# Hybrid decoder layer on 8 cores: whole first loads, half the raw buffers, a longer weight ring in the feed-forward part, and a three-part down sum

## The edit

- The first weight chunk and the first rows are loaded whole instead of in halves. Four chunks go first; the others wait until the low part of the first chunk is made, and the second block of rows (chunk `x 1`) now goes ahead of the rope tables. 44 instead of 22 transposes run on PE at the start. The turning of k1 is put behind the index keys.
- Of the raw buffers of the later stages, the eight in the room of the keys (RAW2) are gone: 4 + 4 are left. The room holds four more ring slots (10 in all) from the chunk `wo 2` on.
- GpSimd makes the lows of the first five gate/up chunks instead of two, and ACT makes the highs of more of them before it turns to x1.
- The gate/up sums take turns in three banks instead of four. The down sums stand in three banks, 512 + 256 + 256 wide, and the last additions and statistics follow in those three pieces.

```diff
--- before.py
+++ after.py
@@ -64,10 +64,11 @@
 ]
-RAW0, RAW1, RAW2, RAW3, RAW4 = 4, 4, 8, 4, 2
-RING = 6
-
-WARM_START, WARM_NORM = 22, 24
+RAW0, RAW1, RAW3, RAW4 = 4, 4, 4, 2
+RING, RING_FFN = 6, 10
+
+WARM_START, WARM_NORM = 44, 24
+AHEAD, POOL_GU = 5, 5
@@ -97,17 +98,22 @@
 FIRST_GU = AT["gu", 0]
+FIRST_FAR = AT["wo", 2]
 EXTRA1 = AT["c", 2]
-EXTRA2 = FIRST_GU + 2
 EARLY = {("k", 3): 0, ("x", 1): 1, ("x", 2): 2, ("ki", 0): 3, ("x", 3): 4, ("x", 4): 5}
-HALVED = [("k", 0), ("x", 0)]
...
     slots, before, last = {}, {}, {}
+    start = IN_RING.index(FIRST_FAR)
+    wrap = (start - 2) % RING
+    order = list(range(RING, RING_FFN)) + [(wrap + n) % RING for n in range(RING)]
     for n, c in enumerate(IN_RING):
-        s = n if n < RING else (n - 2) % RING
+        if c >= FIRST_FAR:
+            s = order[(n - start) % RING_FFN]
+        else:
+            s = n if n < RING else (n - 2) % RING
         slots[c], before[c] = s, last.get(s)
@@ -122,12 +128,10 @@
             free = list(range(RAW0, RAW0 + RAW1)) + free
-        if c == EXTRA2:
-            free = list(range(RAW0 + RAW1, RAW0 + RAW1 + RAW2)) + free
         if NAMES[c][0] == "b":
-            s = RAW0 + RAW1 + RAW2 + NAMES[c][1]
+            s = RAW0 + RAW1 + NAMES[c][1]
         elif NAMES[c] in EARLY:
-            s = RAW0 + RAW1 + RAW2 + EARLY[NAMES[c]]
+            s = RAW0 + RAW1 + EARLY[NAMES[c]]
         else:
@@ -146,7 +150,7 @@
         return c >= AT["q", 2] and i % 2 == 1
-    return c < AT["wo", 2] or c in (FIRST_GU, FIRST_GU + 1)
+    return c < AT["wo", 2] or FIRST_GU <= c < FIRST_GU + POOL_GU
@@ -180,9 +184,9 @@
     for j in range(NGU):
-        after.setdefault(min(AT["gu", 4 * j + 3] + RING - 1, NCH - 1), []).append(("hidden", j))
+        after.setdefault(min(AT["gu", 4 * j + 3] + AHEAD, NCH - 1), []).append(("hidden", j))
         ahead = AT["gu", 4 * j + 5] if j + 1 < NGU else AT["dn", 2 * j]
-        after.setdefault(min(ahead + RING - 1, NCH - 1), []).append(("turned", j))
+        after.setdefault(min(ahead + AHEAD, NCH - 1), []).append(("turned", j))
     order = []
@@ -227,6 +231,8 @@
         w_lo = [at(f"w_lo{n}", W + RINGB * n + RINGB // 2, [P, QI_CHUNK], F32R) for n in range(RING)]
+        w_hi += [at(f"w_hi{RING + n}", KH + 8 * KB * n, [P, CHUNK], F32R) for n in range(RING_FFN - RING)]
+        w_lo += [at(f"w_lo{RING + n}", KH + 8 * KB * n + 4 * KB, [P, CHUNK], F32R) for n in range(RING_FFN - RING)]
         k_hl = at("k_hl", KH, [P, NB, HEADS, P], F32R)
@@ -298,7 +304,6 @@
         raw_b = [at(f"raw_b{n}", V + 4 * KB * n, [P, CHUNK], F32) for n in range(RAW3)]
-        raw += [at(f"raw{RAW0 + RAW1 + n}", KH + 4 * KB * n, [P, CHUNK], F32) for n in range(RAW2)]
         raw += raw_b
@@ -327,7 +332,6 @@
         w_loaded = [sem(f"w_loaded{s}") for s in range(len(raw))]
-        half_loaded = {name: sem(f"half_loaded_{name[0]}") for name in HALVED}
         first_high, first_low = sem("first_high"), sem("first_low")
@@ -412,19 +416,16 @@
         def take_high(act, c):
-            if NAMES[c] in HALVED:
-                act.wait_ge(half_loaded[NAMES[c]], 16)
-            else:
-                act.wait_ge(w_loaded[RAW_SLOT[c]], 16 * RAW_TURN[c])
+            act.wait_ge(w_loaded[RAW_SLOT[c]], 16 * RAW_TURN[c])
             if c in RING_SLOT:
...
                     released(act, RING_BEFORE[c])
+                elif c >= FIRST_FAR:
+                    act.wait_ge(s_ready, HEADS)
             high, low, whole = *parts(c), raw_of(c)
...
                 act.activation(first, whole_first, ACT.Copy).then_inc(first_high, 1)
-            if NAMES[c] in HALVED:
-                act.wait_ge(w_loaded[RAW_SLOT[c]], 16 * RAW_TURN[c])
             act.activation(high, whole, ACT.Copy).then_inc(w_high, 1)
@@ -448,7 +449,11 @@
         def gate_bank(j):
-            return 4 + (j + 2) % 4
+            return 4 + (j + 2) % 3
+
+        def down_tile(n):
+            bank = {0: 0, 512: 1, 512 + PW: 7}[n.start]
+            return ps[:, bank, 0:n.stop - n.start]
@@ -489,9 +494,7 @@
                 elif RAW_BEFORE[c] is None:
-                    if c >= EXTRA2:
-                        sp.wait_ge(s_ready, HEADS)
-                    elif c >= EXTRA1:
+                    if c >= EXTRA1:
                         sp.wait_ge(proj_ready, UNIT["v3"] + 1)
@@ -510,20 +513,15 @@
-            def load_half(name, src, half):
-                c, n = AT[name], slice(half * CHUNK // 2, (half + 1) * CHUNK // 2)
-                done = w_loaded[RAW_SLOT[c]] if half else half_loaded[name]
-                sp.dma_start(raw[RAW_SLOT[c]][:, n], src[:, n]).then_inc(done, 16)
-
-            for half in range(2):
-                load_half(("k", 0), wstream[W_ROW[AT["k", 0]]], half)
-                load_half(("x", 0), xs[0], half)
-            for c in range(AT["k", 1], AT["x", 1]):
+            for c in range(AT["k", 3]):
+                load(c)
+            low_made(sp, AT["k", 0])
+            for c in range(AT["k", 3], AT["x", 2]):
                 load(c)
...
             sp.dma_start(rope_mine[:], rope_own).then_inc(rope_loaded, 16)
-            for c in range(AT["x", 1], AT["q", 0]):
+            for c in range(AT["x", 2], AT["q", 0]):
                 load(c)
@@ -690,14 +688,13 @@
             index_keys(0)
-            project("k2", {12: turns["k0"]})
+            project("k2", {14: turns["k0"]})
             index_keys(1)
-            turn("k1")
             index_keys(2)
             index_keys(3)
-            project("qi", {12: turns["k2"]})
+            project("qi", {6: turns["k1"], 20: turns["k2"]})
             project("k3")
-            project("k4", {9: turns["qi"]})
+            project("k4", {8: turns["qi"]})
             project("k5", {8: turns["k3"], 9: dot[0:2], 12: dot[2:3], 15: dot[3:4], 18: dot[4:5], 21: dot[5:6]})
@@ -829,8 +826,8 @@
                 dst = ps[:, gate_bank(j), :]
-                if j >= 4:
-                    pe.wait_ge(hid_done, j - 3)
+                if j >= 3:
+                    pe.wait_ge(hid_done, j - 2)
                 for k in range(KT):
@@ -850,12 +847,11 @@
                 last = j == NGU - 1
-                halves = (slice(0, 512), slice(512, DM))
-                for i, n in [(i, n) for n in halves for i in range(2)] if last else [(i, n) for i in range(2) for n in halves]:
+                for i, n in [(i, n) for n in ENDS for i in range(2)] if last else [(i, n) for i in range(2) for n in ENDS]:
                     c = AT["dn", 2 * j + i]
...
                     hi, lo = parts(c)
-                    mm = three(ps[:, n.start // 512, :], (hid_hi[j % 2][:, i, :], hid_lo[j % 2][:, i, :]), (hi[:, n], lo[:, n]),
+                    mm = three(down_tile(n), (hid_hi[j % 2][:, i, :], hid_lo[j % 2][:, i, :]), (hi[:, n], lo[:, n]),
                                j == 0 and i == 0, last and i == 1)
@@ -954,20 +950,19 @@
             turned_high("k0")
-            highs(AT["qi", 0])
+            highs(AT["qi", 1])
             copy_out("k2")
-            highs(AT["qi", 1])
-            turned_high("k1")
             highs(AT["q", 0])
...
             act.activation(ki_part[:], KI[upper, :], ACT.Copy).then_inc(ki_part_out, 1)
+            turned_high("k1")
             turned_high("k2")
...
             copy_out("k3")
+            turned_high("qi")
             highs(AT["q", 2])
-            turned_high("qi")
             copy_out("k4")
@@ -1018,15 +1013,15 @@
                                        ).then_inc(conv_hi, 1)
-            highs(AT["wo", 3])
+            highs(FIRST_GU + 3)
             act.wait_ge(o_turned, 1)
...
             act.activation(o_square[:], o_row[:], ACT.Square, accum_out=o_ssq).then_inc(o_squared, 1)
-            highs(FIRST_GU + 2)
+            highs(FIRST_GU + 4)
             act.activation(spare, eps_col, ACT.Silu)
-            highs(FIRST_GU + 5)
+            highs(FIRST_GU + 6)
             for p in range(PIECES):
@@ -1047,7 +1042,7 @@
                 if what == "chunk":
-                    if n >= FIRST_GU + 5:
+                    if n >= FIRST_GU + 6:
                         take_high(act, n)
@@ -1122,9 +1117,10 @@
             root(c_rs, c_ms).then_inc(conv_rooted, 1)
+            lows(FIRST_GU + 2)
             pool.wait_ge(o_mean, 1)
             root(o_rs, o_ms).then_inc(o_rooted, 1)
-            lows(FIRST_GU + 2)
+            lows(FIRST_GU + POOL_GU)
             pool.wait_ge(var_ready, 1)
@@ -1181,15 +1177,14 @@
             key_low("k0")
-            lows(AT["qi", 1])
-            key_low("k1")
             lows(AT["q", 0])
             rotate_index_keys()
+            key_low("k1")
             key_low("k2")
...
             dve.tensor_tensor(ki_hl[upper, :], ki_raw[:], ki_hl[lower, :].bitcast(F32), ALU.subtract).then_inc(ki_low, 1)
+            query_low("qi", qi_hi, qi_lo)
             lows(AT["q", 2])
-            query_low("qi", qi_hi, qi_lo)
             dve.wait_ge(causal_loaded, 16)
@@ -1363,11 +1358,10 @@
             dve.wait_ge(x1_scaled, 1)
```

(9 more changed lines are left out.)

## The program it belongs to

```python
proj = x @ w_in                                  # q, k, v, qi, ki, wi, gate_b, gate_c, h
q, k, qi, ki = rope(q), rope(k), rope(qi), rope(ki)
score = sum_h(wi * relu(qi . ki))                # causal; the 256 best keys of each query are kept
attn = softmax(q . k_sel / 8) @ v_sel
conv = gate_b * causal_dwconv3(gate_c * h)
mix = concat(rms_norm(attn), rms_norm(conv))
x = layer_norm(alpha * x + mix @ w_out)
gate, up = split(x @ w_gate_up, 2)               # 1024 x 5632
x = layer_norm(alpha * x + (silu(gate) * up) @ w_down)   # 2816 x 1024
```

## The kernel as it stood

| | us |
|---|---|
| time, median of 3 | 326.87 (326.28 to 327.32) |
| the profiled execution's own time | 326.46 |
| its span on the slowest core | 324.7 (cores: 319.7 to 324.7) |
| PE busy | 293.3 (90%) |
| DVE busy | 255.5 (79%) |
| ACT busy | 174.2 (54%) |
| POOL (GpSimd) busy | 101.6 (31%) |
| moved by DMA | 63.79 MB, 196 GB/s on average |

### Profiler output for the unedited kernel

How to read it: one execution, slowest core, us unless ns; L and a number is a source line. 1 busy time by engine, 2 the same in 40 slices (tenths; PEclk the granted TensorE clock), 3 DMA queues, 4 the chain that set the end, 5 groups by cost and what they waited for, 6 DMA issues and landing times.

```text
span 324.7 us, 4171 instructions; the slowest of 8 cores (319.7 to 324.7 us)
## 1 busy us (share of the span) xinstructions
PE 293.3 (90%) x1516; PEld 244.3 (75%) x1516; DVE 255.5 (79%) x364; ACT 174.2 (54%) x235; POOL 101.6 (31%) x86
## 2 busy tenths in 40 slices
PE   5699989999854799999999999997999999999991
PEld 5478978778642578888899999875888888888770
DVE  0658979689999945989994553787999999987866
ACT  2656665474762042043224662845878778776730
POOL 0059828916787282000614930330000000000001
PEclk9599999999997899999999999997999999999996
DMA  5994782302930471180418006999999999999901
GB/s 111 343 318 164 197 235 79 116 3 83 299 137 0 153 248 53 19 306 2 111 55 333 22 15 245 250 285 336 344 339 338 300 309 342 340 336 309 312 7 65
DMA packets 18468, 63.79 MB, mean 196 GB/s; under 512 B 2320, under 2 KB 2576, under 8 KB 18448
## 3 DMA queue, kind: packets, MB, share of 16 engines
q1 hardware_dynamic: 18448, 63.53, 60.4%
HBM read 63.00 MB, written 0.52 MB: 196 GB/s over the span
## 4 chain that ended last, share of the span: by engine, by line
PE 56%; DMA 17%; DVE 17%; ACT 4%; issue 2%; SPq 2%; DVEq 0%; POOL 0%; ACTq 0%
PE banks L606 21%; DMA raw<-wstream 12%; PE banks L559 6%; PE banks L561 6%; PE banks L560 6%; DVE w_lo L437 6%; PE banks L659 4%; PE banks L752 4%; DMA raw_b<-xs 4%; DVE mask L1203 3%; PE banks L742 2%; DMA raw<-wqi 2%; DVE x_lo L437 2%; ACT w_hi L428 2%; DVE k_hl L1166 1%
## 5 line engine op out<-in xcount | busy, mean ns | idle before, releaser
L428 ACT ACTIVATE w_hi<-raw 128x1024 fp32r<-128x1024 f32 (+2 forms) x87 | 89.8, 1043 | 37.4 <-DMA raw<-wstream 16.7
L437 DVE TENSOR_TENSOR w_lo<-raw,w_hi 128x1024 fp32r<-128x1024 f32 (+2 forms) x76 | 92.4, 1234 | 17.4 <-ACT w_hi L428 16.5
L606 PE MATMUL banks<-w_hi,x_hi 128*128 128x512 f32 x128 | 52.2, 408 | 8.4 <-DVE x_lo L435 5.7
L606 PE MATMUL banks<-w_hi,x_lo 128*128 128x512 f32 x128 | 51.4, 401 | 0.0
L606 PE MATMUL banks<-w_lo,x_hi 128*128 128x512 f32 x128 | 51.1, 399 | 0.0
L437 POOL TENSOR_TENSOR w_lo<-raw,w_hi 128x1024 fp32r<-128x1024 f32 x11 | 26.6, 2427 | 45.0 <-ACT w_hi L428 45.0
L1203 DVE TENSOR_SCALAR_CACHE_REDUCE mask<-scores,small 128x1024 bf16<-128x1024 f32 x31 | 39.6, 1278 | 0.9
L1082 POOL TENSOR_TENSOR small<-small 128x1 f32<-128x1 f32 x4 | 2.8, 707 | 116.5 <-DVE small L1299 101.0
L559 PE MATMUL banks<-w_hi,x_hi 128*128 128x512 f32 x88 | 36.2, 411 | 2.3 <-DVE w_lo L437 2.2
L606 PEld LDWEIGHTS banks<-w_hi,x_hi 128*128 128x128 f32 x128 | 24.6, 192 | 15.1 <-DVE x_lo L435 6.3
L561 PE MATMUL banks<-w_hi,x_lo 128*128 128x512 f32 x88 | 35.4, 403 | 0.0
(11 more groups left out here) (179 smaller groups left out, 566.5 us busy)
## 6 DMA issues: line engine op xcount, KB each, us to landing
raw<-wstream SPq DMA_DIRECT2D x92, 512.0 KB, 15.2
raw_b<-wstream SPq DMA_DIRECT2D x5, 512.0 KB, 9.3
raw<-wqi SPq DMA_DIRECT2D x4, 520.0 KB, 5.5
gains<-norms SPq DMA_DIRECT2D x4, 512.0 KB, 8.0
raw<-xs SPq DMA_DIRECT2D x3, 512.0 KB, 15.4
raw_b<-xs SPq DMA_DIRECT2D x2, 512.0 KB, 12.1
raw_s<-xs SPq DMA_DIRECT2D x2, 512.0 KB, 14.7
conv_x<-conv_in SPq DMA_DIRECT2D x1, 520.0 KB, 6.0
```

Of the source, the lines that this page charges most:

```text
L428: act.activation(high, whole, ACT.Copy).then_inc(w_high, 1)
L437: engine.tensor_tensor(low, whole, high.bitcast(F32), ALU.subtract).then_inc(done, 1)
L606: mm = pe.matmul(dst, row, part, start=first, stop=last)
```

## Forecast, written ahead of the run

The feed-forward part was taken as bound by PE, DMA and DVE close behind. Of 4.4 us there 3 were kept, plus 2 at the start: 327 less 5, given as about 321.5 us, between 317.0 and 326.0.

## On the chip

The kernel now needs 1.5% more time.

The changed kernel takes 331.88 us (331.17 to 332.42) against 327.01 us (326.28 to 327.32): slower by 1.5%, ratio 1.0151 with a 95% interval of 1.0122 to 1.0180.

A forecast was written before the change was run, and what follows sets the result against it.

The forecast's parts named there:

- eight raw buffers fewer cost little: Feed-forward loads: losing eight raw buffers costs little by itself; earlier gu2 and gu3 make up for transfers stopping near 216.
- the idle stretch near 180 to 190 us: Before the feed-forward part: nothing is transferred there; gu2 and gu3, no longer waiting for the logits, would fill it.
- the strongest way to a slower kernel: Buffers held during x1, transfers stop some 6 us, DMA ends last, start wins nothing: about 329 us; slower 0.10.
- bound by PE, with DMA close behind: Feed-forward part, from 217 us to the end: PE almost without a gap sets the time, DMA and DVE close behind.
- The wait of 2.15 us: Feed-forward start: PE waits until 222.96 for the third gate/up chunk's low; five lows on GpSimd end it, 2.15 us.
- the slow stretch: Soon after that wait: eight multiplies 0.43 us apart instead of 0.23, lower clock; most likely goes too, another 1.6 us.
- some shorter waits near the end: Near 302 and 311 us: DVE, rid of three lows of 1.22 us each, may end waits of some 0.7 us.
- The start: Second key projection's rows, ahead of the rope tables, land up to 3 us earlier; 2 us taken, all reaching the search.
- The tail and the narrow multiplies: Kernel end and down part: the tail brings nothing; narrow multiplies at 0.118 us, half of 0.233, cost PE about nothing.

## Review

### Why the prediction was wrong

**The main cause.** The change is slower (331.88 us against 327.01) because eight raw buffers, instead of sixteen, cannot carry the transfers over the time in which DVE makes x1. A load waits for a free raw buffer, a buffer is freed by its low part, and DVE makes no low until the last piece of x1 is out. In the changed kernel no load was issued for 7.9 us on the slowest core (217.4 to 225.2; up to 9.5 us on others), the queue held 4 to 7 chunks when that began, and it ran dry or nearly so: over 5 us DMA moved 119 GB/s on that core, where it moved 333 before. The feed-forward part ends with the transfers at this clock, so what was lost was never made up: the part took 103.3 us instead of 99.0. Its last down multiply came 7.6 us after the last chunk had landed, on every core. Two runs show the cause in both directions, timed beside the kernel before and the changed kernel. With five more raw buffers and everything else of the change kept, the ratio to the kernel before fell from 1.0144 to 1.0005, some 4.5 us, and the feed-forward part from 102.5 to 97.0 us. With the eight buffers taken from the kernel before and nothing else changed, the ratio was 1.0258 and that part took 106.5 us.

**The step that failed: "eight raw buffers fewer cost little".** The prediction saw that transfers would stop near 216 us, and let the earlier loads of two chunks in the idle stretch near 180 to 190 us pay for it. The earlier loads did come, and just before the feed-forward part both kernels had moved the same (9.8 against 9.5 MB since 50 us earlier). That was the stock of chunks at the start of the stage. The stop came after it, and it was not paid for: 10 us on, the changed kernel was 1.0 MB behind, 20 us on 1.45 MB, or 4.4 us. What waits in the queue counts as well as what has come: the kernel before had no load issued for about as long (214.5 to 222.8), but 10 to 12 chunks were in the queue on its cores when that began, and the last of them landed 7 to 10 us after the next load was issued. In the changed kernel it was from 1.6 us after that issue to 3.7 us ahead of it, and a new chunk takes some 5 us to land (issued at 225.2, landed at 230.7). The prediction named this as the strongest way to a slower kernel, at 329 us, and gave it too little chance; it came out at 331.9.

**A second step that failed: "bound by PE, with DMA close behind".** It is the other way round at the clock of the result. In four kernels timed at that clock (the changed kernel, the same with thirteen buffers, the kernel before, the same with eight) the last down multiply comes 7.6 to 7.9 us after the last chunk lands, at the median of the cores, though PE was idle for as little as 0.6 and as much as 8.2 us of the part. So the landing of the chunks sets the end: it was at 306.5 us before, at 312.4 after the change and at 304.7 with thirteen buffers. Every microsecond without a transfer had a price, and time that PE saved had little.

**The wait of 2.15 us and the slow stretch: right in kind, but no gain at this clock.** With five lows on GpSimd, PE did not wait for the third chunk any more. The slow stretch, with a granted clock of 0.67 over 5 us, was on seven of the eight cores before. In the changed kernel four have none; on the other four it came earlier, about the first gate/up multiply, after PE's gaps while x1 is made. The prediction took 3 us for both and some shorter waits near the end together. Where PE sets the end, that is about right: at a granted clock of 0.92 over the span, the kernel with thirteen buffers took 2.8 us less than the kernel before (ratio 0.9916), and its feed-forward part 103.3 us, against 106.8 in the kernel before with only the start changed. At the clock of the result it came to nothing in the time (ratio 1.0005 with thirteen buffers), as the transfers set the end there. The stretch of 97.0 us beside the 99.0 before does not show a gain: the two profiled executions took 324.06 and 326.46 us themselves, and come from different sessions.

**A cost that was not in the sum: GpSimd's lows delay x1.** Three of the five lows run from 209.9 to 217.0 us, in front of the root that the normalisation waits for, which was ready to start at 216.2. From the end of the output product to the root it was 1.71 us before and 2.38 after, 0.7 us lost at the median of the cores. This delay is in the kernel with thirteen buffers too, and that kernel is as fast as the one before (1.0005), so it is not the main cause. The prediction had only looked at how long GpSimd is idle, 8.1 and 7.4 us, and not at what stands behind the work that fills it. DVE was slower beside it as well: its first two centring operations on x1 took 1.56 us together, 0.87 before. The Trainium skill says of this, in "SBUF — State Buffer", section "Who interferes with whom", that a VectorE instruction with two SBUF inputs contends with a GpSimd instruction that reads SBUF. The trace agrees: a low of DVE that ran beside a low of GpSimd took 2.36 us (at 203.8 us in the changed kernel), and the one at the same place before, with GpSimd idle, 1.23 us.

**The start: the mechanism held, the gain did not arrive.** The rows of the second block were ready some 2 us earlier (DVE began on their low part at 15.3 us instead of 17.6, medians over the cores; 15.9 and 18.9 on the slowest core of each trace), and the index keys were rotated 2 us earlier. But the change makes the lows of k1 on DVE, 1.4 us, between the rotated keys and their low part, and the first step of the search came only 0.6 us earlier; by the end of the search nothing of it was left. The start alone, put into the kernel before, gave a ratio of 0.9981 (0.9961 to 1.0002) at the lower clock, where 2 us would be 0.994. The step that failed is the one that let all of it reach the search. That the k1 lows are what took it is read from the order of the trace and was not tried by itself; nor was it found where the last 0.6 us went during the search.

**The tail and the narrow multiplies: as predicted, nothing.** From the end of the last down multiply to the end of the kernel it is 7.2 us before and 7.4 after, medians over the cores, and with thirteen buffers, narrow multiplies and three gate/up banks kept, the time was that of the kernel before (1.0005).

**What stays open.** The longer ring and GpSimd's five lows were not tried alone; together with the rest of the change they are worth 3.35 us where both kernels have eight raw buffers (330.0 us against 333.35, same session). The changed kernel itself was not timed at the lower clock; with two down banks, and the same stop of transfers, it was faster there (0.9921). Working the sum of the prediction again, 327 less 5 is 322 and not 321.5 us; nothing hangs on it.

### What to carry to other kernels

A buffer that is freed by an engine must be counted against the longest time in which that engine does something else: the loads in the queue have to last that long, and until the first new one lands. Here that is 8 us and some 5 us more, at 1.6 us a chunk about eight chunks; 4 to 7 were too few, and 9 to 12 were enough. What arrives early adds to the stock once; in a stage that ends with the transfers, the time in which they stop is lost. And before work is put on an idle engine, look at the small step that stands behind it in its order.

### What the runs showed of the hardware

The same kernel, the one before the change, took 336.6 and 325.3 us on the same chip in two sessions. In the later one PE was granted 1.00 through most of the feed-forward part, the 2.4 GHz level, in the earlier one 0.81 to 0.87 on the mean. The Trainium skill, "TensorE: Matmul & The Clock Gate", section "Seeing it yourself", tells of a limiter that takes a die to 13/16 of the clock, 81.2%, when several of its cores run dense matmuls. The 0.81 of a 70 us stretch agrees with it. The other session does not: there all eight cores ran the same multiplies at 1.00, so the limit is not always on. What a change is worth went with it: taking eight raw buffers from the kernel before cost 0.2% (0.0 to 0.4) at the lower clock, where PE hides the transfers, and 2.6% at the higher.

With all eight cores reading, DMA moved 321 to 336 GB/s per core over the 60 us that begin 20 us after the first gate/up multiply, in every kernel and on every core. The Trainium skill puts HBM to one core at about 358 GB/s ("SBUF — State Buffer", section "A bandwidth-pool intuition that's wrong (but worth ruling out)"); the trace stays below it.
